# Spreading the gated merge of one head pair over the inversion levels of the next

## The chip, the cores and the metric

One core of one Trainium2 chip runs the whole step. The metric is the device time of one execution in microseconds (us), lower is better; the time shown for a kernel is the median of several runs.

## The reference

One layer of a decoder with two mixers in parallel, for a prompt of 1024 positions and a group of 8 sampled tokens with the same weights (width 1024, float32):

```
h += W_o( sigmoid(gA) * RWKV7(xn) + sigmoid(gB) * GLA(xn) ),  xn = RMSNorm(h)
h += SwiGLU(RMSNorm(h));  y = RMSNorm(h)
```

The part that matters here is the RWKV-7 mixer with its 16 heads of 64 channels:

```
S_t = S_{t-1} (diag(w_t) - kk_t^T (a_t * kk_t)) + v_t^T k_t ;  o_t = S_t r_t
o = (o - mean) * rsqrt(var + eps) * lnx_g + lnx_b          # per head
bonus = sum(r * k * r_k) * v
rwkv_out = o + bonus
merged = sigmoid(gate_a) * rwkv_out + sigmoid(gate_b) * gla_out
```

## The kernel before

Channels lie on the 128 partitions and positions along the free axis, so the 1024 channels are 8 tiles and each tile holds two heads, a "pair". The kernel goes through stages: the input norm; the low-rank inputs; four GLA heads; eight RWKV-7 pairs; W_o; the feed-forward network; the last norm. The order of the work on each engine is written out by hand, engine by engine, and the engines meet at counting semaphores.

The recurrence of a pair is done in 16 chunks of 64 positions (`CR` = 64, `NC` = 16). Within a chunk a triangular 64x64 matrix has to be inverted. `chunk_products` on TensorE and `second_phase` on VectorE do this for all 16 chunks of a pair together:

- Transposes and Gram products ("grams") fill the arrays `LT`, `X_`, `Y`, `GT`, `AK`. VectorE multiplies each with a mask as it leaves the banks (L1401 to L1410) and then makes the first `X_` and `Y` (L1414, L1415).
- Five levels (`LEVELS` = 2, 4, 8, 16, 32) double the size of the inverted blocks. Each level works in two halves of 8 chunks (`hf` = 0, 1). TensorE's order in a level is LX0, LX1, X0, Y0, X1, Y1, each a group of 16 products of 64x64. VectorE follows each group with one instruction of 128x512: the two masks of LX0 and LX1 into `PP` (L1421), and then for each half the update of `X_` (L1431) and that of `Y` (L1435). In the last level X0 and X1 are left out.
- What TensorE waits for: LX1 of a level for the `Y` update of half 1 of the level before (it frees bank 4) and for its `X_`; X0 for the mask `PP` of half 0; X1 for that of half 1.

After the levels TensorE computes the gate projection of the pair (`merge_gate`, 24 products with 338 to 348 columns, L505) and then three head sums over `RK`, the bonus product r * k * r_k (`head_sums(RK, ...)`), for which it waits on the semaphore `rkr`. VectorE does the following in the same stretch of program: the gated merge of the pair before, in five parts (`merge`), then the bonus product (L1441), then the bonus itself out of three banks (L1444). ScalarE computes `TG`, the tanh of the gate projection, and its first piece waits for `merged`, since the merge still reads the `TG` of the pair before.

`merge` needs the inverse deviation of the pair before. ScalarE makes it (`norm_root`, semaphore `dev_ready`) out of head sums that TensorE does right ahead of the first level. Each operation of `merge` but the last is followed on VectorE by a wait for its own end (`st`).

The eight pairs are a software pipeline. A loop over i = 1 to 7 runs the 48 chunk steps of pair i - 1 together with the input projections of pair i, and then `second_phase` and `chunk_products` of pair i with the merge of pair i - 1. Pair 0 is ahead of the loop and has no merge; the merge of pair 7 stands behind the loop and isn't touched.

A helper records every matmul, so that all of them have line L505 (waits ahead of them L509, L510); ScalarE's functions have L870.

Of the kernel before, what the change touches and what calls it, by code (L numbers as in the profile page):

```python
# [30 lines left out]
ALU = mybir.AluOpType  # L31
# [56 lines left out]
def hybrid_step(nc, xT, prevT, gains, consts, w_lo, w_glo, mu_lo, w_gla, w_gla2, glapar, w_pair, par,  # L88
                gla_s, wkv_s, w_o, w_gu, w_d, yT, shT, wkvp, glap, wkvs, glas):
    with ExitStack() as ctx:  # L90
# [21 lines left out]
        def sem(name):  # L112
            return ctx.enter_context(nc.semaphore(name))

        def at(off, *dims):
            n = 1
            for d in dims:
                n *= d
            assert off + n <= 53200
            v = arena[:, off:off + n]  # L120
            if len(dims) == 1:
                return v
            names = "abcd"[:len(dims)]
            return v.rearrange("p (" + " ".join(names) + ") -> p " + " ".join(names),
                               **{names[j]: dims[j] for j in range(1, len(dims))})
# [30 lines left out]
        def take(n):  # L156
            nonlocal o
            s = o
            o += n + (-n % 8)
            return s  # L160
# [32 lines left out]
        R = at(take(TS), TS)  # L193
# [9 lines left out]
        KP = at(take(TS), TS)  # L203
# [5 lines left out]
        RK = at(take(TS), TS)  # L209
# [118 lines left out]
        rkr = sem("bonus_product_ready")  # L328
# [64 lines left out]
        def base(i):  # L393

            return J_PAIR if isinstance(i, int) and i == 0 else i * PER_PAIR + (J_PAIR - 2)
# [735 lines left out]
        def _(dve):  # L1131
            V_ = nc.vector
# [8 lines left out]
            def loop_step(i, per):  # L1141

                base, n = steps[0], [0]

                def inner(ins):
                    ins.then_inc(v_step, 1)
                    n[0] += 1
                    dve.wait_ge(v_step, i * per + (base + n[0]))

                def end(passes):  # L1150
                    assert n[0] == per, n[0]
                    steps[0] = base + per * passes
                return inner, end
# [43 lines left out]
            with dve.Fori(0, GH) as h:  # L1197
                st, end = loop_step(h, 9)
# [69 lines left out]
            def par1(j):  # L1268
                return CUR[:, j:j + 1]
# [92 lines left out]
            def merge(i, job, part, st):  # L1362

                if part < 3:
                    c0, n = PB[part]
                    dve.wait_ge(dev_ready, i + 1)
                    st(V_.tensor_tensor(O[:, c0:c0 + n], O[:, c0:c0 + n], EM[:, c0:c0 + n], ALU.mult))
                if part == 3:
                    st(V_.tensor_scalar(O, O, LNP[:, 0:1], LNP[:, 1:2], ALU.mult, ALU.add))
                    st(V_.tensor_tensor(O, O, RK[:, 0:T], ALU.add))  # L1370
                if part == 4:
                    st(V_.scalar_tensor_tensor(O, TG[:, 0:T], 1.0, O, ALU.add, ALU.mult))
                    st(V_.tensor_copy(STG[:, i, :], TG[:, T:TS]))
                    st(V_.tensor_copy(SB[:, i, :], RK[:, T:TS]))
                    V_.tensor_tensor(MG[:, i, 0:T], MG[:, i, 0:T], O, ALU.add).then_inc(merged, 1)

            def second_phase(i, previous, st):
                job = base(i) + 6
# [10 lines left out]
                if previous:  # L1389
                    centre(i - 1, job + 1, st)  # L1390
                    job = job + 2
# [24 lines left out]
                for lv in range(len(LEVELS)):  # L1416
# [10 lines left out]
                    for hf in range(2):  # L1427
                        cs = slice(8 * hf, 8 * hf + 8)
                        if lv < len(LEVELS) - 1:
# [5 lines left out]
                        V_.tensor_tensor(Y[:, cs, :], Y[:, cs, :],  # L1435
                                         bank[YBANK[hf]][:, :].rearrange("p (c t) -> p c t", t=CR),
                                         ALU.subtract).then_inc(inv_yr, 1)
                if previous:
                    for part in range(5):
                        merge(i - 1, job, part, st)  # L1440
                V_.scalar_tensor_tensor(RK, R, par1(P_RK), KP, ALU.mult, ALU.mult).then_inc(rkr, 1)  # L1441
                for b, (c0, n) in enumerate(TB):
                    dve.wait_ge(done[b], job + 2)
                    V_.tensor_tensor(RK[:, c0:c0 + n], bank[b][:, 0:n], V[:, c0:c0 + n],  # L1444
# [10 lines left out]
            for s in range(SLOTS):  # L1455
                first_phase(0, s, step)
            second_phase(0, False, step)
            with dve.Fori(1, NP) as i:
                st, end = loop_step(i - 1, 20)
                begin(i)  # L1460
                for s in range(SLOTS):
                    chunk_side(i - 1, s)
                    first_phase(i, s, st)
                second_phase(i, True, st)
                end(NP - 1)
# [198 lines left out]
```

## Time and profile before

| | |
|---|---|
| time, median of 3 runs | 2961.95 us (2961.86 to 2963.46) |
| time of the profiled execution | 2963.46 us |
| its span, first to last instruction | 2961.4 us |
| mean granted TensorE clock | 0.931 |
| TensorE (PE) busy | 2702.5 us, 91% |
| VectorE (DVE) busy | 891.7 us, 30% |
| ScalarE (ACT) busy | 590.4 us, 20% |
| GpSimd (POOL) busy | 19.1 us, 1% |

The profile is of one execution; times in it are us from the start of the span. PE is TensorE's matmuls, PEld its weight loads. A float32 matmul is two instructions of PE, so a group of 16 products shows 32. PE counts as busy while matmuls are in its pipeline; a wait of some tenths of a us between two groups mostly disappears in that. A share of busy time is a mean over stages with different limits: what an instruction more or less is worth has to be read in its own stage.

### The profile page before, as it was taken

What the parts mean: (1) busy time and instruction counts of PE and PEld (TensorE: products, weight loads), DVE (VectorE), ACT (ScalarE), POOL (GpSimd) and SP (SyncE); (2) the same over time, 40 slices, a digit from 0 to 9 for tenths busy, and PEclk for the clock granted to TensorE, in tenths of its full rate; (3) what the DMA queues carried; (4) which work ended last, traced back from release to release, by engine and by line L of the source; (5) the groups of instructions that cost most, each with busy time, mean ns of one, the idle gap of its engine ahead of it and who ended that gap; (6) DMA issues with size and microseconds to landing.
All of it is one profiled execution on the core that took longest, in us unless ns stands there. A gap on an engine that the chain in (4) does not pass through costs nothing.

```text
span 2961.4 us, 53939 instructions
## 1 busy us (share of the span) xinstructions
PE 2702.5 (91%) x23205; PEld 2056.6 (69%) x23205; DVE 891.7 (30%) x1624; ACT 590.4 (20%) x921; POOL 19.1 (1%) x26
## 2 busy tenths in 40 slices
PE   5979797979999999999999999819699999999997
PEld 3656565756766676757585857609699999986665
DVE  1121212124444353635362625372311111100001
ACT  2221212122131212121211212121322222200001
POOL 0000000000000000000000000000000000000000
PEclk9989898989998989999998989659899999999999
DMA  3010101010000000000000000012011111120111
GB/s 138 15 59 14 59 14 59 14 45 23 9 25 10 24 10 7 27 1 33 1 25 8 25 8 3 30 74 83 8 50 42 50 42 50 42 73 20 39 39 57
DMA packets 20280, 100.33 MB, mean 34 GB/s; under 512 B 4672, under 2 KB 4864, under 8 KB 16272
## 3 DMA queue, kind: packets, MB, share of 16 engines
q1 hardware_dynamic: 18480, 88.44, 8.5%
q0 software_dynamic: 1632, 9.21, 0.9%
q8 instruction: 159, 2.61, 0.4%
q14 instruction: 9, 0.07, 0.0%
HBM read 86.30 MB, written 11.34 MB: 33 GB/s over the span
## 4 chain that ended last, share of the span: by engine, by line
PE 89%; DVE 6%; issue 2%; ACT 2%; DMA 0%; DVEq 0%; SPq 0%; ACTq 0%
PE bank L505 89%; ACT arena L870 1%; DMA arena<-in_consts 0%; DVE arena L1260 0%; DVE arena L1262 0%; DVE arena L1414 0%; DVE arena L1173 0%; DVE arena L1547 0%; ACT L870 0%; DVE arena L1247 0%; DVE merged_low L1477 0%; DVE arena L1566 0%; DVE x_low L1551 0%; DVE arena L1237 0%; DVE arena L1406 0%
## 5 line engine op out<-in xcount | busy, mean ns | idle before, releaser
L505 PE MATMUL bank<-arena 64*64 64x64 f32 (+9 forms) x19426 | 2105.4, 290 | 213.9 <-DVE arena L1505 58.0
L505 PEld LDWEIGHTS bank<-arena 64*64 64x64 f32 (+2 forms) x19426 | 1459.9, 154 | 857.5 <-issue 429.4
L505 PE MATMUL bank<-merged_high,gate_up_high 128*128 128x344 f32 x1056 | 338.6, 321 | 23.5 <-DVE gate_up_low L1536 23.5
L505 PE MATMUL bank<-x_low,gate_up_high 128*128 128x344 f32 x1056 | 338.0, 320 | 0.0
L505 PE MATMUL bank<-merged_high,gate_up_low 128*128 128x344 f32 x1056 | 337.9, 320 | 0.0
L870 ACT ACTIVATE arena<-arena 128x64 f32<-128x64 f32 (+7 forms) x289 | 178.2, 634 | 689.4 <-DVE arena L1562 309.5
L505 PEld LDWEIGHTS bank<-merged_high,gate_up_high 128*128 128x128 f32 x1056 | 199.0, 188 | 24.1 <-issue 24.1
L505 PEld LDWEIGHTS bank<-merged_high,gate_up_low 128*128 128x128 f32 x1056 | 199.0, 188 | 0.0
L505 PEld LDWEIGHTS bank<-x_low,gate_up_high 128*128 128x128 f32 x1056 | 198.9, 188 | 0.0
L870 ACT ACTIVATE arena<-bank,arena 128x348 f32<-128x348 f32 (+3 forms) x180 | 97.2, 548 | 331.5 <-PE bank L505 324.8
L870 ACT ACTIVATE arena<-bank 128x344 f32 (+4 forms) x114 | 52.1, 457 | 512.6 <-PE bank L505 279.4
L1536 DVE TENSOR_TENSOR gate_up_low<-arena,gate_up_high 128x1024 fp32r<-128x1024 f32 x44 | 53.8, 1225 | 307.4 <-ACT gate_up_high L1107 307.4
L870 ACT ACT_TABLE_LOAD x77 | 98.8, 1283 | 36.6 <-DVE arena L1308 19.1
L1562 DVE TENSOR_TENSOR arena<-bank,arena 128x344 f32 x24 | 12.4, 517 | 293.0 <-PE bank L505 293.0
L1107 ACT CAST gate_up_high<-arena 128x1024 fp32r<-128x1024 f32 x44 | 46.1, 1049 | 259.2 <-DMA arena<-in_w_gu 259.1
L1343 DVE COPY arena<-bank 128x64 f32<-128x64 f32 x128 | 28.7, 224 | 195.2 <-PE bank L505 195.0
L1350 DVE SCALAR_TENSOR_TENSOR arena<-bank,arena 128x64 f32<-128x64 f32 x128 | 36.4, 284 | 132.6 <-PE bank L505 132.1
L1542 DVE TENSOR_TENSOR arena<-bank,arena 128x344 f32 (+1 forms) x66 | 33.9, 514 | 109.3 <-PE bank L505 109.3
L505 PE MATMUL bank<-merged_high,wo_high 128*128 128x344 f32 x192 | 62.4, 325 | 4.6 <-DVE wo_low L1521 4.6
L1346 DVE COPY arena<-bank 128x64 f32<-128x64 f32 x128 | 28.7, 224 | 124.7 <-PE bank L505 124.4
L1421 DVE TENSOR_TENSOR arena<-bank,arena 128x512 f32<-128x512 f32 x80 | 55.3, 692 | 24.3 <-PE bank L505 24.3
L505 PE MATMUL bank<-merged_low,wo_high 128*128 128x344 f32 x192 | 62.0, 323 | 0.0
(131 smaller groups left out, 1002.4 us busy)
## 6 DMA issues: line engine op xcount, KB each, us to landing
arena<-in_w_gu SPq DMA_DIRECT2D x44, 512.0 KB, 3.6
arena<-in_w_pair SPq DMA_DIRECT2D x8, 1600.0 KB, 6.8
arena<-in_w_gla SPq DMA_DIRECT2D x4, 3072.0 KB, 9.6
arena<-in_w_d SPq DMA_DIRECT2D x7, 1408.0 KB, 6.0
arena<-in_xT SPq DMA_DIRECT2D x16, 516.0 KB, 7.0
out_yT<-arena SPq DMA_DIRECT2D x8, 516.0 KB, 3.0
arena<-in_gla_s POOLq DMA_DIRECT2D x4, 1024.0 KB, 5.1
out_glas<-arena POOLq DMA_DIRECT2D x4, 1024.0 KB, 4.1
```

The lines of the kernel that those rows point to most:

```text
L505: return nc.tensor.matmul(out, lhsT, rhs, start=start, stop=stop)
L870: return nc.scalar.activation(out, in_, func, bias=bias, scale=scale)
L1107: nc.scalar.copy(WGHR[q][:, :], WGL[q].rearrange("p k n -> p (k n)")).then_inc(gu_hi, 1)
L1343: V_.tensor_copy(RH, bank[3][:, 0:HD]).then_inc(rhs_ready, 1)
L1346: V_.tensor_copy(U, bank[4][:, 0:HD]).then_inc(u_ready, 1)
L1350: V_.scalar_tensor_tensor(SS[(c + 1) % 2], bank[5][:, 0:HD], DC[:, c:c + 1], SD, ALU.mult, ALU.add).then_inc(s_ready, 1)
L1421: V_.tensor_tensor(PP[:, cs, :], lx, over(CON[:, C_OFF + 64 * lv:C_OFF + 64 * lv + 64], 8), ALU.mult).then_inc(inv_c, 1)
L1536: V_.tensor_tensor(WGLR[q][:, :], WGL[q].rearrange("p k n -> p (k n)"), WGHR[q][:, :].bitcast(F32), ALU.subtract).then_inc(gu_lo, 1)
L1542: V_.tensor_tensor(ACTV[:, ft, c0:c0 + n], bank[b][:, 0:n], ACTV[:, ft, c0:c0 + n], ALU.mult).then_inc(out_of[b], 1)
L1562: V_.tensor_tensor(H[:, m, c0:c0 + n], bank[b][:, 0:n], H[:, m, c0:c0 + n], ALU.add).then_inc(out_of[b], 1)
```

## The change

The five parts of the merge are taken from behind the last level and put into the levels: part 2 * lv + hf comes behind the `Y` update of half hf in level lv. So parts 0 and 1 are in level 0, parts 2 and 3 in level 1 and part 4 in level 2. For larger numbers `merge` does nothing. The bonus product is put at the end of level 2, behind part 4. This holds for pair 0 too, which has no merge. No instruction is added or taken away on any engine; TensorE's and ScalarE's programs are the same.

```diff
@@ -1435,10 +1435,11 @@
                         V_.tensor_tensor(Y[:, cs, :], Y[:, cs, :],
                                          bank[YBANK[hf]][:, :].rearrange("p (c t) -> p c t", t=CR),
                                          ALU.subtract).then_inc(inv_yr, 1)
-                if previous:
-                    for part in range(5):
-                        merge(i - 1, job, part, st)
-                V_.scalar_tensor_tensor(RK, R, par1(P_RK), KP, ALU.mult, ALU.mult).then_inc(rkr, 1)
+                        if previous:
+                            merge(i - 1, job, 2 * lv + hf, st)
+                    if lv == 2:
+
+                        V_.scalar_tensor_tensor(RK, R, par1(P_RK), KP, ALU.mult, ALU.mult).then_inc(rkr, 1)
                 for b, (c0, n) in enumerate(TB):
                     dve.wait_ge(done[b], job + 2)
                     V_.tensor_tensor(RK[:, c0:c0 + n], bank[b][:, 0:n], V[:, c0:c0 + n],
```

## Rows read from the trace of the kernel before

**Rows 1.** The page, part 1: busy time and share of the span.

```profile
PE 2702.5 (91%) x23205; PEld 2056.6 (69%) x23205; DVE 891.7 (30%) x1624; ACT 590.4 (20%) x921; POOL 19.1 (1%) x26
```

**Rows 2.** The page, part 4: the chain that ended last, by engine.

```profile
PE 89%; DVE 6%; issue 2%; ACT 2%; DMA 0%; DVEq 0%; SPq 0%; ACTq 0%
```

**Rows 3.** Timeline of VectorE, levels 0 and 1: start, us, instruction, idle before.

```profile
1043.12 0.69 DVE L1421 TENSOR_TENSOR arena<-bank,arena 128x512 f32<-128x512 f32 x1 [0.20 <-PE bank L505]
...
1048.15 0.69 DVE L1435 TENSOR_TENSOR arena<-arena,bank 128x512 f32<-128x512 f32 x1 [0.25 <-PE bank L505]
1049.08 0.69 DVE L1421 TENSOR_TENSOR arena<-bank,arena 128x512 f32<-128x512 f32 x1 [0.25 <-PE bank L505]
1050.17 0.69 DVE L1421 TENSOR_TENSOR arena<-bank,arena 128x512 f32<-128x512 f32 x1 [0.40 <-PE bank L505]
1051.31 0.69 DVE L1431 TENSOR_TENSOR arena<-arena,bank 128x512 f32<-128x512 f32 x1 [0.44 <-PE bank L505]
1052.24 0.69 DVE L1435 TENSOR_TENSOR arena<-arena,bank 128x512 f32<-128x512 f32 x1 [0.24 <-PE bank L505]
1053.17 0.69 DVE L1431 TENSOR_TENSOR arena<-arena,bank 128x512 f32<-128x512 f32 x1 [0.24 <-PE bank L505]
1054.11 0.69 DVE L1435 TENSOR_TENSOR arena<-arena,bank 128x512 f32<-128x512 f32 x1 [0.24 <-PE bank L505]
```

**Rows 4.** Timeline of TensorE around the same levels.

```profile
1041.94 44.01 PE L505 MATMUL bank<-arena 64*64 64x64 f32 x950 [0.20 <-DVE arena L1414]
1089.79 30.36 PE L505 MATMUL bank<-arena 64*64 64x64 f32 x186 [3.84 <-issue]
```

**Rows 5.** Timeline of VectorE behind the last level of the same pair.

```profile
1070.77 1.61 DVE L1367 TENSOR_TENSOR arena<-arena 128x342 f32<-128x342 f32 x3
1072.41 0.81 DVE L1369 TENSOR_SCALAR arena<-arena 128x1024 f32<-128x1024 f32 x1
1073.26 1.23 DVE L1370 TENSOR_TENSOR arena<-arena 128x1024 f32<-128x1024 f32 x1
1074.52 1.22 DVE L1372 SCALAR_TENSOR_TENSOR arena<-arena 128x1024 f32<-128x1024 f32 x1
...
1076.55 1.23 DVE L1375 TENSOR_TENSOR arena<-arena 128x1024 f32 x1 [0.16 <-DVE arena L1374]
1077.69 1.29 DVE L1441 SCALAR_TENSOR_TENSOR arena<-arena 128x1032 f32<-128x1032 f32 x1
1084.83 1.68 DVE L1444 TENSOR_TENSOR arena<-bank,arena 128x344 f32<-128x344 f32 x3 [5.85 <-PE bank L505]
```

**Rows 6.** Stretches: window, length, busy us of each engine, then granted clock.

```profile
1041.94:1070.80 28.86, 28.72 (x899) 27.77 (x900) 20.31 (x31) 2.72 (x3) 0.00 (x0) 1.00 0.02 4
1070.80:1084.80 14.00, 14.00 (x50) 9.24 (x49) 7.54 (x11) 1.37 (x3) 0.00 (x0) 1.00 0.00 1
```

**Rows 7.** Timeline of the next pair: ScalarE's last step, VectorE's first `X_` update.

```profile
1200.70 1.06 ACT L870 ACTIVATE arena<-arena 128x1024 f32<-128x1024 f32 x1
...
1202.34 0.69 DVE L1431 TENSOR_TENSOR arena<-arena,bank 128x512 f32<-128x512 f32 x1 [0.53 <-PE bank L505]
```

**Rows 8.** The groups of lines: count, busy us, mean ns, idle before.

```profile
L1441 DVE SCALAR_TENSOR_TENSOR arena<-arena 128x1032 f32<-128x1032 f32 x8 | 10.3, 1286 | 0.0
```

**Rows 9.** Timeline of TensorE: two idle stretches of between two and three us.

```profile
81.96 1.97 PE L505 MATMUL bank<-arena 16*128 16x348 f32 x6 [2.70 <-DVE arena L1201]
...
737.26 2.93 PE L505 MATMUL bank<-arena 64*64 64x64 f32 x84 [2.12 <-DVE arena L1414]
```

**Rows 10.** Stretches behind these and behind the loop's start; columns as in rows 6.

```profile
83.80:87.20 3.40, 3.20 (x7) 1.89 (x7) 1.31 (x3) 3.32 (x5) 0.00 (x0) 0.50 0.80 287
87.20:90.60 3.40, 3.40 (x13) 2.27 (x12) 2.48 (x2) 2.06 (x2) 0.00 (x0) 0.99 0.00 0
...
737.30:760.00 22.70, 22.65 (x739) 22.36 (x741) 16.19 (x24) 0.00 (x0) 0.00 (x0) 1.00 0.02 4
1090.80:1107.80 17.00, 17.00 (x85) 8.91 (x84) 4.45 (x8) 4.89 (x10) 0.00 (x0) 0.50 0.00 1
```

## The prediction

> **What bounds the kernel now.** I read the page first. TensorE is busy for 91% of the span [rows 1], and the chain that ended last is TensorE for 89% and VectorE for 6% [rows 2]. That says only that VectorE's work is cheap where TensorE has other work meanwhile. The change moves VectorE's instructions from one stage to another, so I need to know for each of the two stages whether TensorE waits for VectorE there.
>
> The stage they leave: the stretch behind the last level. VectorE starts the merge at 1070.77 and ends the bonus product at 1077.69 + 1.29 = 1078.98, 8.2 us later [rows 5]. In that stretch TensorE runs the gate projection without a gap, 14.00 us busy of 14.00 [rows 6], and only then asks for the bonus product. VectorE has by then been idle for 5.85 us (the row of L1444 in [rows 5]). So these 8.2 us are hidden whole, with over 5 us to spare.
>
> The stage they enter: the five levels. TensorE is busy for 28.72 of 28.86 us and VectorE for 20.31 [rows 6], and the timeline shows TensorE in one piece from 1041.94 on [rows 4]. Busy time makes this look like TensorE's stage with 8.5 us of room on VectorE, about as much as is moved. The timeline of VectorE shows otherwise [rows 3]. Its starts are 0.93 us apart where a group of products follows the one before without a wait (1051.31, 1052.24, 1053.17, 1054.11). But the step from 1049.08 to 1050.17 is 1.09 and that to 1051.31 is 1.14. At these two places in a level, LX1 and X0, TensorE already waits for VectorE. The room on VectorE is not one piece, but about 0.24 us ahead of each instruction, and the two engines hand work to each other in a ring.
>
> Three numbers let me step through this ring. The first group starts at 1041.94 [rows 4] and VectorE starts on its result at 1043.12 [rows 3], 1.18 later. The update of `Y`, half 1, ends at 1048.15 + 0.69 = 1048.84, and LX1 started at 1050.17 - 1.18 = 1048.99: TensorE restarts 0.15 after what it waited for. The mask of half 0 ends at 1049.77, and X0 started at 1051.31 - 1.18 = 1050.13: here it restarts after 0.36. A whole level lasts 1049.08 - 1043.12 = 5.96.
>
> **The change part by part.** In a level, counted from the start of the first mask, VectorE's six instructions start at 0, 1.09, 2.23, 3.16, 4.09 and 5.03, and the next level's mask at 5.96; each ends 0.69 later [rows 3]. What stands behind a moved part on VectorE is late when the part is longer than the room ahead of it.
>
> - Parts 0, 1 and 2 are a third of L1367's 1.61 each, 0.54, with the wait for their own end 0.55 [rows 5]. Part 0 in level 0 stands behind the `Y` update of half 0, which ends at 3.85. The next one starts at 4.40 instead of 4.09, and the `Y` update of half 1 at 5.09 instead of 5.03. It ends at 5.78; part 1 takes until 6.33, where 5.96 was due. The mask, and with it X0 of level 1, is 0.36 late. Part 2 costs 0.06 in the same way, which part 3 takes up.
> - Part 3 lasts from 1072.41 to 1074.52, 2.11 us [rows 5]. It begins at 5.78 in level 1 and ends at 7.89 for a mask due at 5.96. X0 of level 2 is 1.93 late.
> - Part 4 lasts from 1074.52 to 1077.69, 3.17 us, two small copies included [rows 5]. It begins at 3.85 in level 2 and ends at 7.02. The `X_` and the `Y` update of half 1 follow, and the latter ends at 8.40 instead of 5.72, at best 0.05 earlier by overlap of neighbours. LX1 of level 3 is 2.65 late.
> - The bonus product lasts 1.29 [rows 8], of which neighbours overlap a few hundredths, so 1.25. It ends at 9.63, the mask of half 0 at 10.32, and X0 starts at 10.68, where 1.05 + 5.96 = 7.01 was due. That is 3.67 late, 1.0 more than LX1 was.
>
> Together 0.36 + 1.93 + 2.65 + 1.0 = 5.9 us for a pair with a merge, of which there are seven. Pair 0 has only the bonus product: 5.72 + 1.25 = 6.97 for a mask due at 5.96, 1.0 us. Sum: 7 x 5.9 + 1.0 = 42.3 us. The bounds of this sum: nothing lasts longer in its new place than its row says (below, 38 if every neighbour overlaps by 0.05 and part 0 and 1 find room), and 48 if each of the four restarts costs 0.2 more.
>
> What comes back behind the levels: nothing, since the 8.2 us were hidden. ScalarE's tanh no longer waits for the merge, but only the head sums need the bank that it frees, after all 14.00 us of the gate projection [rows 6]. TensorE's 3.84 us ahead of the next pass ended on no engine's work [rows 4], and stay. The wait on `dev_ready` moves up too. In the next pair ScalarE ends that step at 1200.70 + 1.06 = 1201.76, while part 0 comes behind the `Y` update that follows the `X_` update of 1202.34, so at 1202.34 + 0.93 + 0.69 = 1203.96 [rows 7]. It is hidden by 2.2 us, and if it were late, it would cost what it is late. No DMA moves and no queue is passed.
>
> **TensorE's clock.** New in the levels are idle stretches: 1.9 us in level 2, and 2.6 us in level 3 with 0.93 us of products and then another 1.0. In the trace of before an idle stretch of 2.12 us in front of the levels left the granted clock at 1.00, and one of 2.70 us [rows 9] was followed by 3.40 us at 0.50, the lower level of 1.2 GHz, and then by 0.99 with dense products [rows 10]. After the 3.84 us at the loop's start the clock was 0.50 for 17 us [rows 4, 10], in a stage whose chunk steps are thin. Mine is nearest to the 2.70: 2.6 us and 1.0 with little between. So I take one fall per merged pair with 3.4 us at half clock in dense work, which costs half of it, 1.7 us. The bounds are 0 (as after 2.12 us) and 8.5 us (17 us at half). 7 x 1.7 = 11.9 us.
>
> In the levels of before TensorE makes a short wait of 0.15 or 0.36 us twice in each level [rows 3], and the granted clock is 1.00 throughout [rows 6]. The Trainium skill, "TensorE: Matmul & The Clock Gate", section "A second HAM failure mode: psum-queue depth-cycling", says that frequent micro-idles between groups of matmuls, while PSUM banks are cycled, can be enough to make the clock go up and down. By that rule longer waits would keep the clock low through several levels, which is the third rival below; the trace doesn't agree for waits as short as before's, and shows nothing for longer ones.
>
> **Sum.** 42.3 + 11.9 = 54.2 us on the profiled execution's own 2963.46 gives 3017.7 (its span is 2961.4, with 2.1 around it). It lies 1.5 above the median, so against the median of the runs I expect 2961.95 + 54.2 = 3016.
>
> **Rivals.**
>
> 1. The same stalls, but the clock stays at 1.00, as after 2.12 us [rows 9, 10]. Then 2961.95 + 42.3 = 3004. For it: each idle stretch by itself is under 2.70. Against it: two of them stand almost together.
> 2. The stalls are smaller. If only the long parts 3 and 4 counted in part, because VectorE catches up in later gaps, the cost would be near half, 2983. Against it: LX1 and X0 wait for VectorE in each level, so nothing lost is caught up.
> 3. The clock stays low through much of the levels and the gate projection: 17 us at half for each merged pair instead of 3.4, so 7 x 6.8 = 48 us more, 3064. For it: the rule above. Against it: 3.40 us were enough with dense products [rows 10], and groups follow densely behind level 3.
> 4. Not slower: the stretch that VectorE leaves is what holds TensorE, by a path that the busy times don't show, from the merge to the tanh to the bank. The 8.2 us would then come back in each of seven pairs, 57 us against the 42 of stalls, 2947. It decides only where the bonus product ends later than the gate projection, so where that lasted under 8.2 us; it lasts 14.00 [rows 6]. I know of nothing for it.
>
> **How the numbers follow.** Chances: forecast 0.62, rival 1 0.20, rival 2 0.07, rival 3 0.08, rival 4 0.03. The forecast's own range is 3007 to 3031 (stalls of 38 to 48, a fall that costs 1 to 3 us). With rival 1 it becomes 2999 to 3032, which leaves out rivals 2 to 4, under 0.2. A measurement of this kernel can tell about 0.2%, 6 us, from no change. Rival 4 is shared between faster and same: faster 0.02, same 0.02, slower 0.96.
>
> **What would show it.** In the profile after: L1441 and L1367 to L1375 between rows of L1435 and L1421; TensorE waiting for VectorE inside the levels, once for about 1.9 and once for about 2.6 us, then 1.0; the levels longer by 5.9 us in loop pairs and 1.0 in pair 0, before the clock is counted; the gate projection still without a gap, VectorE idle ahead of L1444 for some 14 us instead of 5.85; a stretch at 0.50 in or right behind level 3. A wait of ScalarE's or on `dev_ready` in level 0 would show that I misjudged its margin, and a clock of 1.00 there would show rival 1. I am wrong altogether if TensorE had work that it could take ahead while VectorE merges, or if the pass gets shorter behind the levels.

## The result and the profile after

The changed kernel takes 3012.1 us (median of 4 runs, 3008.92 to 3015.84) against 2962.47 us before: a ratio of 1.0168, with a 95% interval of 1.015 to 1.0185. It is slower by 49.6 us. I had forecast 3016 us, in a range of 2999 to 3032.

The page of the changed kernel, busy time and the chain by engine:

```profile
PE 2713.6 (90%) x23205; PEld 2067.2 (69%) x23205; DVE 885.3 (29%) x1624; ACT 590.5 (20%) x921; POOL 19.1 (1%) x26
...
PE 86%; DVE 8%; issue 3%; ACT 2%; DMA 0%; DVEq 0%; SPq 0%; ACTq 0%
```

The instructions are the same in number as in [rows 1], and their busy times within 1%. In the chain VectorE's share has gone from 6% to 8% and TensorE's from 89% to 86% [rows 2]. Some work that lay beside TensorE's now lies ahead of it. Where, TensorE's timeline over one merged pair shows (start, us, instruction, idle before it):

```profile
1381.12 8.19 PE L505 MATMUL bank<-arena 64*64 64x64 f32 x256 [0.20 <-DVE arena L1414]
1389.60 5.97 PE L505 MATMUL bank<-arena 64*64 64x64 f32 x192 [0.29 <-DVE arena L1421]
1397.42 4.88 PE L505 MATMUL bank<-arena 64*64 64x64 f32 x160 [1.85 <-DVE arena L1421]
1404.73 1.15 PE L505 MATMUL bank<-arena 64*64 64x64 f32 x32 [2.43 <-DVE arena L1435]
1406.74 25.13 PE L505 MATMUL bank<-arena 64*64 64x64 f32 x310 [0.86 <-DVE arena L1421]
1436.21 14.00 PE L505 MATMUL bank<-arena 64*64 64x64 f32 x69 [4.34 <-issue]
```

Before, these levels were one piece of 44.01 us with what follows [rows 4]. Now there are four breaks: 0.29 ahead of X0 in level 1, 1.85 ahead of X0 in level 2, 2.43 ahead of LX1 in level 3 and 0.86 ahead of X0 in level 3. VectorE in the same pair shows what stood in the way:

```profile
1394.19 0.81 DVE L1369 TENSOR_SCALAR arena<-arena 128x1024 f32<-128x1024 f32 x1
1395.03 1.23 DVE L1370 TENSOR_TENSOR arena<-arena 128x1024 f32<-128x1024 f32 x1
1396.38 1.29 DVE L1421 TENSOR_TENSOR arena<-bank,arena 128x512 f32<-128x512 f32 x2
...
1400.15 1.22 DVE L1372 SCALAR_TENSOR_TENSOR arena<-arena 128x1024 f32<-128x1024 f32 x1
...
1402.17 1.23 DVE L1375 TENSOR_TENSOR arena<-arena 128x1024 f32 x1 [0.16 <-DVE arena L1374]
1403.31 0.68 DVE L1431 TENSOR_TENSOR arena<-arena,bank 128x512 f32<-128x512 f32 x1
1403.91 0.68 DVE L1435 TENSOR_TENSOR arena<-arena,bank 128x512 f32<-128x512 f32 x1
1404.51 1.29 DVE L1442 SCALAR_TENSOR_TENSOR arena<-arena 128x1032 f32<-128x1032 f32 x1
1405.71 1.28 DVE L1421 TENSOR_TENSOR arena<-bank,arena 128x512 f32<-128x512 f32 x2
...
1430.76 1.67 DVE L1445 TENSOR_TENSOR arena<-bank,arena 128x344 f32<-128x344 f32 x3 [13.97 <-PE bank L505]
```

The updates and masks that follow a merge part start with no idle time ahead of them: their inputs had been there, and VectorE was late. In the last row VectorE idles for 13.97 us behind the levels, where it had idled for 5.85 [rows 5]. The stage that lost the work gained only idle time.

The clock over the same pair (window, length, busy us by engine, then granted clock):

```profile
1381.12:1406.00 24.88, 20.05 (x640) 19.38 (x640) 20.41 (x31) 2.72 (x3) 0.00 (x0) 1.00 0.01 3
1406.00:1409.40 3.40, 2.66 (x50) 2.69 (x52) 1.64 (x3) 0.00 (x0) 0.00 (x0) 0.51 0.02 5
1409.40:1416.80 7.40, 7.40 (x215) 6.99 (x212) 4.86 (x8) 0.00 (x0) 0.00 (x0) 0.99 0.01 2
```

Behind the 2.43 us of idle time the granted clock is at its lower level (1.2 GHz) for 3.4 us, and back at the upper one (2.4 GHz) with dense products. Who made TensorE wait in the pairs' stage of the changed kernel (us in total, times, longest us); before, the trace names L1421 and L1435 for none of TensorE's waits there:

```profile
PE bank L505 <- DVE arena L1421: 21.7, 22, 1.9
PE bank L505 <- DVE arena L1435: 16.7, 7, 2.4
```

I measured each pair's levels in both traces from the start of L1414 to that of the last L1435, the gate stage from there to the first L1444 (L1445 after), and listed the stretches at half clock in them (us):

```
pair             0      1      2      3      4      5      6      7    sum
levels before  30.03  29.60  29.60  29.60  29.79  29.60  29.79  30.32  238.3
levels after   30.90  37.76  37.87  36.35  36.36  36.68  36.38  36.37  288.7
half clock       -     6.8   3.4x2   3.4    3.4    3.4    3.4    3.4
gate stage     14.66 in every pair, before and after
```

The levels grew by 50.3 us, the span by 49.2. The difference is made of small ones elsewhere (1.6 more ahead of the pairs, 0.4 less between them, 2.2 less behind them).

### The profile page after: what moved, and what is told of

It is laid out like the page before. It is cut to its first block, busy times and chain, and to the rows that moved or that the text cites. A ratio compares the mean times of both kernels' runs of the same rounds, so it can differ in the third digit from the quotient of the medians.

```text
span 3010.6 us, 53925 instructions
## 1 busy us (share of the span) xinstructions
PE 2713.6 (90%) x23205; PEld 2067.2 (69%) x23205; DVE 885.3 (29%) x1624; ACT 590.5 (20%) x921; POOL 19.1 (1%) x26
## 4 chain that ended last, share of the span: by engine, by line
PE 86%; DVE 8%; issue 3%; ACT 2%; DMA 0%; DVEq 0%; SPq 0%; ACTq 0%
PE bank L505 86%; ACT arena L870 1%; DMA arena<-in_consts 0%; DVE arena L1260 0%; DVE arena L1262 0%; DVE arena L1370 0%; DVE arena L1414 0%; DVE arena L1372 0%; DVE arena L1421 0%; DVE arena L1173 0%; DVE arena L1548 0%; DVE arena L1442 0%; DVE arena L1431 0%; ACT L870 0%; DVE arena L1247 0%
## 5 line engine op out<-in xcount | busy, mean ns | idle before, releaser
L505 PE MATMUL bank<-merged_high,wo_low 128*128 128x344 f32 x192 | 61.8, 322 | 0.0
```

The costliest lines, as they stand in the source:

```text
L505: return nc.tensor.matmul(out, lhsT, rhs, start=start, stop=stop)
```

## The experiments

Eight kernels were run; each ratio is to runs of the kernel before on the same chip.

One thing has to be known for reading the totals. Between the gate stage of a pair and the levels of the next lie the chunk steps, whose instructions no experiment changes. In the profiles these seven stretches together still last between 768.0 us (experiment 5) and 783.5 (experiment 1), with 89 and 123 us of them at half clock; before, it was 779.3 with 106. So a total that moves by under 10 us doesn't by itself measure what happened in the levels; the levels' own times do.

**1. The bonus product back at the end.**

```diff
-                    if lv == 2:
-
-                        V_.scalar_tensor_tensor(RK, R, par1(P_RK), KP, ALU.mult, ALU.mult).then_inc(rkr, 1)
+                V_.scalar_tensor_tensor(RK, R, par1(P_RK), KP, ALU.mult, ALU.mult).then_inc(rkr, 1)
```

> The five merge parts sit in the levels as in the changed kernel; only the bonus product is back behind the last level. Theory (each part costs what it exceeds the room ahead of it): the last 1.0 us stall of each pair goes, pair 0 is as before, so the stalls are 7 x 4.9 = 34 us. The 2.65 us idle stretch in level 3 stands alone now. If it alone brings the granted clock down once a pair, at 1.0 to 1.7 us each, the time is 3004 to 3009 us; if it took the second stall as well to do so, 2997. Rival (VectorE's total time in the levels counts, 49.6 us for 8.2 us moved): 6.9 of 8.2 us are moved, so 7 x 6.9 / 8.2 x 7.0 = 41 us, 3004, with pair 0's levels unchanged too.

Measured: 3001.49 us, ratio 1.0116 (1.0092 to 1.014). The four runs spread from 2987.41 to 3009.24. Of the profiled one, the slowest of them, TensorE's timeline and the clock:

```profile
1394.16 4.88 PE L505 MATMUL bank<-arena 64*64 64x64 f32 x160 [1.85 <-DVE arena L1421]
1401.47 18.95 PE L505 MATMUL bank<-arena 64*64 64x64 f32 x316 [2.43 <-DVE arena L1435]
```

```profile
1402.90:1406.30 3.40, 3.40 (x72) 3.40 (x69) 1.70 (x3) 0.00 (x0) 0.00 (x0) 0.50 0.02 5
```

The 0.86 is gone, the other breaks are the same, and one idle stretch of 2.43 us was enough for the clock to fall in the six merged pairs that have it. Their levels last 35.6 us. Pair 1 is different. There the clock had fallen already behind the 1.85 us in level 2, and no second fall came behind the shortened stretch of 1.68 us in level 3 (levels of 34.85 us):

```profile
903.56 6.43 PE L505 MATMUL bank<-arena 64*64 64x64 f32 x160 [1.85 <-DVE arena L1421]
```

```profile
904.60:908.00 3.40, 3.40 (x71) 3.40 (x68) 2.22 (x3) 0.00 (x0) 0.00 (x0) 0.50 0.02 5
```

The four runs of this kernel spread over 22 us, and their mean granted clock goes with it: 0.925, 0.927, 0.930 and 0.935 from the slowest to the fastest. That fits stretches at half clock which come in some runs and not in others; only one run has a profile, so where they lie in the others isn't shown. The total-time rival (3004) isn't told apart by this run.

**2. The same work, cut finer.**

```diff
                 if part == 3:
                     st(V_.tensor_scalar(O, O, LNP[:, 0:1], LNP[:, 1:2], ALU.mult, ALU.add))
+                if part == 4:
                     st(V_.tensor_tensor(O, O, RK[:, 0:T], ALU.add))
-                if part == 4:
+                if part == 5:
                     st(V_.scalar_tensor_tensor(O, TG[:, 0:T], 1.0, O, ALU.add, ALU.mult))
...
+                if part == 6:
                     V_.tensor_tensor(MG[:, i, 0:T], MG[:, i, 0:T], O, ALU.add).then_inc(merged, 1)
...
-                    if lv == 2:
+                    if lv == 3:
```

> All of the moved work is in the levels, but cut finer and spread over four of them: parts 0 and 1 in level 0; part 2 and the scaling by lnx_g (0.85 us) in level 1; the addition of the bonus (1.26) and the gate product with its copies (1.7) in level 2; the addition into MG (1.14) and the bonus product (1.25) in level 3. Theory: stalls of 0.36, 0.67, 0.77, 1.47, 0.65 and 1.0 us, together 4.9 a pair, 7 x 4.9 + 1.0 = 35 us, and no idle stretch is long enough to bring the granted clock down: 2998 us, clock 1.00 all through the levels. Rival A (VectorE's total time in the levels counts): same 8.2 us, so 3012 as the changed kernel. Rival B (many short waits bring the clock down too): 3005 to 3025, with stretches at 0.50 in the levels.

Measured: 2993.62 us (2990.07 to 2997.88), ratio 1.0108 (1.0093 to 1.0124). All 8.2 us are in the levels, and it costs 31 us instead of 50. In the profiled execution the levels last 274.0 us in all, 35.7 more than before against 50.3 in the changed kernel, and 8.7 us less passed between the pairs. So it isn't VectorE's time in the levels that counts. TensorE over one pair without a fall:

```profile
1379.12 6.13 PE L505 MATMUL bank<-arena 64*64 64x64 f32 x192 [0.29 <-DVE arena L1423]
1385.68 2.98 PE L505 MATMUL bank<-arena 64*64 64x64 f32 x95 [0.42 <-DVE arena L1423]
...
1393.96 4.88 PE L505 MATMUL bank<-arena 64*64 64x64 f32 x160 [1.64 <-DVE arena L1423]
1399.25 1.15 PE L505 MATMUL bank<-arena 64*64 64x64 f32 x32 [0.40 <-DVE arena L1437]
1401.25 4.04 PE L505 MATMUL bank<-arena 64*64 64x64 f32 x70 [0.85 <-DVE arena L1423]
```

And the clock of this pair's levels, behind that of a stretch in another pair:

```profile
1232.40:1235.80 3.40, 3.36 (x63) 3.39 (x65) 0.97 (x2) 0.00 (x0) 0.00 (x0) 0.50 0.02 5
1370.50:1404.50 34.00, 29.68 (x900) 28.24 (x901) 26.74 (x40) 2.86 (x3) 0.00 (x0) 1.00 0.01 3
```

This kernel gives the price of a fall: its levels last 34.1 us in the four merged pairs without one, and 35.40, 35.62 and 35.62 in the three with 3.4 us at half clock. A fall costs 1.3 to 1.5 us. I had expected none; behind 1.64 us of idle time, with shorter waits beside it, they came in three of seven pairs. Rival B was right that they can come, and the 4.5 us that a pair without one grew were 4.9 in my sum.

**3 and 4. The same pieces at two places.** 3.8 us of the merge in the levels, the rest at the end, cut as in experiment 2.

```diff
+                    if previous:
+                        for part in {1: (0, 1), 2: (2,), 3: (3,), 4: (4,)}.get(lv, ()):
+                            merge(i - 1, job, part, st)
```

In experiment 3 this stands behind the `Y` update of half 1, in experiment 4 right behind the two masks, ahead of the loop over the updates.

> Of the kernel before, 3.8 us of merge work are moved into the levels, each piece behind the Y update of half 1: parts 0 and 1 (1.1 us) in level 1, part 2 (0.55) in level 2, the scaling (0.85) in level 3, the addition of the bonus (1.26) in level 4. The rest and the bonus product stay at the end. Theory: each delays the next level's first mask by its length less 0.24 us: 0.86 + 0.31 + 0.61 + 0 (nothing follows level 4) = 1.8 a pair, 12.5 us: 2975. Rival (total time in the levels counts, 7.0 us for 8.2): 7 x 3.8 x 7.0 / 8.2 = 23 us, 2985.

> The same 3.8 us of merge work in the same levels as in the run with the pieces behind the Y update, but each ahead of the level's first X update, right behind the two masks. Theory: from the end of the second mask at 1.78 us of a level to the Y update of half 1 at 5.03 VectorE has 3.25 us for three updates of 0.69, so 1.18 us are free there, and X and Y updates of half 0 are not needed before the next level. All pieces fit: no stall, 2962 us, within 0.2% of before. Rival (total time in the levels counts): 2985, as with the other placing.

Measured: behind the update 2969.93 us, ratio 1.0026 (1.0015 to 1.0037); behind the masks 2961.0 us, ratio 0.9998 (0.9989 to 1.0007). In level 1 the same two operations, first of experiment 3:

```profile
1056.78 0.69 DVE L1437 TENSOR_TENSOR arena<-arena,bank 128x512 f32<-128x512 f32 x1 [0.24 <-PE bank L505]
1057.39 1.06 DVE L1367 TENSOR_TENSOR arena<-arena 128x342 f32<-128x342 f32 x2
1058.57 1.29 DVE L1423 TENSOR_TENSOR arena<-bank,arena 128x512 f32<-128x512 f32 x2
1060.79 0.69 DVE L1433 TENSOR_TENSOR arena<-arena,bank 128x512 f32<-128x512 f32 x1 [0.93 <-PE bank L505]
```

and of experiment 4:

```profile
1052.15 1.05 DVE L1367 TENSOR_TENSOR arena<-arena 128x342 f32<-128x342 f32 x2
1053.33 0.69 DVE L1436 TENSOR_TENSOR arena<-arena,bank 128x512 f32<-128x512 f32 x1
1053.94 0.68 DVE L1440 TENSOR_TENSOR arena<-arena,bank 128x512 f32<-128x512 f32 x1
1054.55 0.69 DVE L1436 TENSOR_TENSOR arena<-arena,bank 128x512 f32<-128x512 f32 x1
1055.48 0.69 DVE L1440 TENSOR_TENSOR arena<-arena,bank 128x512 f32<-128x512 f32 x1 [0.25 <-PE bank L505]
1056.41 0.69 DVE L1423 TENSOR_TENSOR arena<-bank,arena 128x512 f32<-128x512 f32 x1 [0.25 <-PE bank L505]
```

In experiment 3 the step from the `Y` update of half 1 to the mask is 1058.57 - 1056.78 = 1.79 us, 0.86 more than 0.93. In experiment 4 three updates run one upon the other, and the fourth has its 0.25 us of idle time again: VectorE has caught up before anyone needs it. The cost of a moved instruction is set by the room of what stands behind it, and not by its length alone. Most merged pairs of experiment 4 have levels of 29.93 us and a gate stage of 14.32, 44.25 together as before. Experiment 3's have levels of 31.29 us (one 31.98), 1.7 more than before, where 1.8 was expected; its time is 7.7 us above before, not 12.5, with the interval from 4.4 to 11. Its profiled execution is the slowest of its seven, and there the span is 11.7 us above before's and the levels 11.3.

**5. More work in the hidden stage.**

```diff
-                V_.scalar_tensor_tensor(RK, R, par1(P_RK), KP, ALU.mult, ALU.mult).then_inc(rkr, 1)
+                for n in range(5):
+                    V_.scalar_tensor_tensor(RK, R, par1(P_RK), KP, ALU.mult, ALU.mult).then_inc(rkr, 1)
+                    dve.wait_ge(rkr, i * 5 + n + 1)
...
-                gate(rkr, i + 1)
+                gate(rkr, i * 5 + 5)
```

> Kernel before, with the bonus product computed five times in its old place behind the merge, each time waiting for its own end; the value is the same. Adds 4 x 1.3 = 5.2 us of VectorE to that stretch for each of eight pairs. Theory (the stretch is hidden with 5.85 us to spare): no change within 0.2%, 2962. Rival (VectorE holds TensorE there, so that moving work out of it gives time back): 8 x 5.2 = 42 us more, 3004.

Measured: 2958.82 us, ratio 0.9995 (0.9986 to 1.0004). VectorE behind the levels, and TensorE's head sums:

```profile
1078.14 6.61 DVE L1442 SCALAR_TENSOR_TENSOR arena<-arena 128x1032 f32<-128x1032 f32 x5
1085.94 1.67 DVE L1446 TENSOR_TENSOR arena<-bank,arena 128x344 f32<-128x344 f32 x3 [1.20 <-PE bank L505]
```

```profile
1085.09 1.97 PE L505 MATMUL bank<-arena 128*128 128x344 f32 x6 [0.43 <-DVE arena L1442]
```

Over 5 us more in each pair bring the stage to its edge: TensorE waits for 0.43 us, and the gate stage lasts 15.33 instead of 14.66. That is some 5 us over the pairs; the total shows none of it, since the stages around it were 11 us shorter in this run, where the stretches at half clock behind the loop's start were 10.2 to 17.1 us instead of 13.7 to 20.5. The rival's 42 us are out.

**6 and 7. TensorE's gate products in its waiting places.** In the changed kernel (6) and in the kernel before (7), with `some_gates(n)` issuing the next n of the 24 `merge_gate` products:

```diff
                     for hf in range(2):
+                        some_gates(GATES_L[lv][hf])
                         if lv == 0:
                             gate(inv_xr, i * 9 + 1)
...
                     for hf in range(2):
+                        some_gates(GATES_X[lv][hf])
                         gate(inv_c, i * 10 + (2 * lv + hf + 1))
```

> Changed kernel, with part of TensorE's 24 gate products (0.58 us each) moved from behind the levels to the places where it waits for VectorE: 1 ahead of X0 in levels 0, 1 and 4, 4 ahead of X0 and 1 ahead of X1 in level 2, 5 ahead of LX1 and 3 ahead of X0 in level 3, 1 ahead of LX1 in levels 1, 2 and 4. Theory (cost is TensorE waiting, nothing else): the stalls of 0.36, 1.93, 2.65 and 1.0 us are filled, and the old restarts of 0.15 and 0.2 us too (about 1.6 us a pair, 8 pairs, 13 us); no fall of the clock in the levels. 2949 us. Rival (part of the cost is VectorE's work itself, or the clock): stays at or above 2970.

> Kernel before, with 9 of the 24 gate products interleaved: one ahead of X0 in each level and one ahead of LX1 in levels 1 to 4. Theory: TensorE's short waits at these two places (0.15 and 0.2 us) are filled, 4 x 0.15 + 5 x 0.2 = 1.6 us a pair, 8 x 1.6 = 13 us: 2949. Rival (the restarts are pipeline cost that no other work fills): 2962, or above by the cost of changing between 64x64 and 128x128 products.

Measured: 6 takes 2968.83 us, ratio 1.0029 (1.0015 to 1.0042); 7 takes 2965.09 us, ratio 1.0015 (1.0005 to 1.0024). I had 2949 for both, so both missed: in 7 the rival of a price for the change between products came true, and 6 lies at the 2970 of its rival. Experiment 6, TensorE and the clock in one pair's levels:

```profile
1042.82 45.59 PE L506 MATMUL bank<-arena 64*64 64x64 f32 x950 [0.20 <-DVE arena L1424]
```

```profile
1041.00:1085.00 44.00, 43.80 (x945) 35.26 (x944) 28.80 (x43) 4.89 (x7) 0.00 (x0) 1.00 0.01 3
```

TensorE is in one piece again, with the merge still in the levels, and the clock stays at 1.00. All eight pairs last the same, 42.23 us of levels and 3.61 behind them, the one without a merge too. Levels and gate stages of the eight pairs together last 39.2 us less than in the changed kernel, and the total is 43 us lower. So some 39 of the 50 us went with TensorE's waiting and the clock falls that came of it; the split isn't exact, as the gate products also fill the short waits that stood there before, and have a price of their own. The 11.1 us that are left in the pairs can be this price of mixing the two kinds of products: experiment 7, which has no merge in its levels, has its pairs 12.9 us longer than before. (Less time between the pairs, 5.6 us in experiment 6 and 10.7 in 7, hides much of this in the totals.) Two masks of experiment 7 with one gate product between their groups:

```profile
1053.05 0.69 DVE L1431 TENSOR_TENSOR arena<-bank,arena 128x512 f32<-128x512 f32 x1 [0.24 <-PE bank L506]
...
1054.91 0.69 DVE L1431 TENSOR_TENSOR arena<-bank,arena 128x512 f32<-128x512 f32 x1 [1.17 <-PE bank L506]
```

The step is 1.86 us, 0.77 more than 1.09 [rows 3], where the product takes 0.58 among its like and the filled wait should have given 0.15 back. A gate product between groups of 64x64 products costs some 0.35 us more than its time.

Experiment 7 pays a second price. With nine products fewer behind the levels, the gate projection no longer hides the merge and the bonus product whole, and TensorE waits for the latter ahead of its head sums:

```profile
1089.23 1.97 PE L506 MATMUL bank<-arena 128*128 128x344 f32 x6 [0.39 <-DVE arena L1451]
```

Its gate stage lasts 9.39 us in pair 0, which has no merge, and 10.01 to 10.10 in the others. That is some 4.5 of the 12.9 us.

**8. TensorE's two waits in the other order**, in the kernel before.

```diff
-                        gate(inv_c, i * 10 + (2 * lv + hf + 1))
                         gate(inv_yr, i * 11 + (1 if lv == 0 else 2 * lv + hf))
+                        gate(inv_c, i * 10 + (2 * lv + hf + 1))
```

> Kernel before; ahead of X0 and X1 TensorE's two waits are in the other order, first the one for the Y update, which is long done, then the one for the mask. Theory: the restart behind the mask falls from 0.36 to 0.15 us, so X0 follows LX1 without a wait; 5 levels x 8 pairs x 0.2 = 8 us less, 2954. Rival: the 0.2 us are no matter of the order of the waits: 2962.

Measured: 2953.99 us, ratio 0.9977 (0.9967 to 0.9987), 7.5 us under the kernel before and so faster than both kernels. VectorE's first mask, second mask and first update in level 1:

```profile
1048.42 0.69 DVE L1421 TENSOR_TENSOR arena<-bank,arena 128x512 f32<-128x512 f32 x1 [0.24 <-PE bank L505]
1049.51 0.69 DVE L1421 TENSOR_TENSOR arena<-bank,arena 128x512 f32<-128x512 f32 x1 [0.40 <-PE bank L505]
1050.44 0.69 DVE L1431 TENSOR_TENSOR arena<-arena,bank 128x512 f32<-128x512 f32 x1 [0.24 <-PE bank L505]
```

The last step is 0.93 instead of 1.14 [rows 3]. The agreement of the total with the expected 8 us is closer than that of its parts. In the profiled execution the levels are 5.5 us shorter: 0.9 to 1.45 in four pairs and 0.1 to 0.4 in the other four, where single steps are longer for a reason that stays open. Another 4.1 us less pass between the pairs.

## Why the prediction was right

**The stage left is hidden.** Right: the gate stage is 14.66 us in every pair before and after, and VectorE's idle time ahead of the head sums grew to 13.97, where I had said some 14. Experiment 5 loads the stage until it just shows.

**The stage entered is a ring.** Right: the same 3.8 us cost 7.7 us at one place and nothing at the other (experiments 3 and 4). Busy times, which gave VectorE 8.5 us of room, say nothing of this. One reading was off. The 0.15 and 0.36 us are times from VectorE's end to TensorE's restart, and what TensorE lost there is 1.09 - 0.93 = 0.16 and 1.14 - 0.93 = 0.21 us. At X0 this wasn't VectorE being late: experiment 8 takes the 0.21 away by the order of the waits alone. What the argument needed held, as X0 had no room either.

**The four stalls.** From the first group's start at 1381.12, X0 of level 1 starts 8.48 later, X0 of level 2 16.30, LX1 of level 3 23.61 and X0 of level 3 25.62. Before, it was 8.19, 14.15, 18.97 and 20.11, from [rows 3, 4] with 5.96 us for each further level. The delays grew by 0.29, 1.86, 2.49 and 0.87, where I had 0.36, 1.93, 2.65 and 1.0: together 5.51 instead of 5.9, and 0.87 instead of 1.0 in pair 0. My steps took each instruction at its full length; VectorE starts one up to 0.1 us before the row of the one before ends, as 1403.31 + 0.68 against 1403.91 shows. Seven pairs and pair 0 make 39.4 us, where I had 42.3.

**The clock.** Right in kind, and near in size partly by luck. I had one fall of 3.4 us in each merged pair at 1.7 us, 11.9 us in all. There was at least one in each, and the rest of the levels' growth is 50.3 - 39.4 = 10.9 us. Two errors partly cancel in this. A fall was cheaper than I had it, as part of the half-clock stretch falls on a wait (a pair with one fall: 36.36 - 29.6 - 5.51 = 1.25). And pairs 1 and 2 had twice the time at half clock, one of pair 2's stretches as early as behind the 1.85 us in level 2, which I had not counted on.

**Rival 1** (clock stays at 1.00) rested on the 2.12 us ahead of pair 0's levels that left it there [rows 9, 10]. That row was not dependable. The same idle stretch of 2.12 us stands in all ten profiles, and in three of them (experiments 1, 4 and 5) a fall follows. TensorE's row in experiment 4, and the clock behind it:

```profile
738.24 6.95 PE L505 MATMUL bank<-arena 64*64 64x64 f32 x178 [2.12 <-DVE arena L1416]
```

```profile
739.00:742.40 3.40, 3.40 (x81) 3.40 (x78) 1.68 (x4) 0.00 (x0) 0.00 (x0) 0.58 0.00 0
```

So 2.12 us can go either way, and my weighing of 2.12 against 2.70 was luckier than it was sound. **Rival 2** failed: nothing lost at LX1 and X0 was caught up. **Rival 3** failed: each fall but one lasted 3.4 us. The Trainium skill, "TensorE: Matmul & The Clock Gate", section "A second HAM failure mode: psum-queue depth-cycling", has the clock go up and down under frequent micro-idles. In experiment 2, with waits of up to 1.64 us, it did so in three of seven pairs, and in the four others stayed at 1.00, so the traces agree in part. **Rival 4** failed with experiment 5.

What stays open: whether the spread of experiment 1's runs is all clock, what decides whether an idle stretch of 1.6 to 2.1 us brings the clock down, and why the time between the pairs differs from kernel to kernel, which keeps the totals of experiments 5 and 7 from showing all that their pairs grew by. Whether the faster executions of experiment 3 were shorter there too, or in the levels, isn't shown.

## What to carry to other kernels

When two engines hand work to each other in a ring, the bound engine can look busy throughout while it waits for the other at one or two places in each turn; the steps between the other engine's starts show it. Work put into such a ring costs nothing ahead of an instruction whose result is needed late, as long as it fits into the room there, and nearly its full length ahead of one that is waited for; the sum of idle times doesn't tell which. Before moving work out of a stage, see whether the stage hid it, and reckon with a fall of the matmul clock behind each idle stretch of about two us that the move makes.

## What the runs showed of the hardware

- The granted clock fell behind idle stretches of TensorE of 1.64 us (three times in seven in experiment 2, with shorter waits beside it), 1.85 (once in seven in the changed kernel and once in seven in experiment 1), 2.12 (three times in ten) and 2.43 (all six times in experiment 1). Under dense products it mostly came back after 3.4 us, and each fall cost 1.2 to 1.5 us.
- Two waits in a row ahead of a group cost TensorE 0.2 us when the late one stands first, and nothing when it stands last: 0.36 us from mask to restart against 0.15. With the order changed the kernel took 7.5 us less.
- A 128x128 product with 338 to 348 columns put between groups of 64x64 products cost 0.92 us in place of 0.58 (worked out from two masks of experiment 7).
